# Squares of a norm added on Pool and VectorE, a margin in the order, and scores placed at the bank's border

### Which function is being tuned?

```python
def rmsnorm(x, g):
    inv = lax.rsqrt(jnp.mean(x * x, axis=-1, keepdims=True) + NORM_EPS)
    return x * inv * g

for i in range(DEPTH):
    hp = rmsnorm(xp, norm_mix_pre[i])
    mp = short_conv_mixer(hp, ...) if i == 0 else chunk_attention_prompt(hp, ...)
    xp = xp + rmsnorm(mp, norm_mix_post[i])
    fp = swiglu_ffn(rmsnorm(xp, norm_ffn_pre[i]), ffn_w_gate_up[i], ffn_w_down[i])
    xp = xp + rmsnorm(fp, norm_ffn_post[i])

def one_chunk(c):          # 64 queries read 576 keys: 512 before the chunk and its own 64
    s = q_c @ k_c.T * HEAD_DIM ** -0.5 + bias
    return softmax(s) @ v_c
```

### What does the change do?

Five things change. (1) `square_in` of the norm ahead of a sub-layer no longer feeds TensorE: the first square goes to `acc`, and the other seven are added to it by `add_in`, on the engine that `pick` names (Pool or VectorE, the last two on VectorE); `total` then issues one matmul with ones. (2) The additions of the norm behind a sub-layer go through the same `add_in`, and the additions of the residual use `pick` instead of taking turns. (3) The scheduler's start time of a TensorE request is its data's time plus 1.2 us, of a weight load plus 3.0 us, bounded below by the engine's clock. (4) The scores of a chunk start at column 64c of the two banks, so the previous tile's keys end at the bank's border and this tile's start there: two pairs of matmuls for each chunk instead of up to three. (5) No bank is held for the sum while the squares are made.

```diff
+PE_LATE = 1.2
+SP_LATE = 3.0
...
+        self.late = (PE_LATE if eng == "pe" else 0.0) if late is None else late
...
     def _start(self, req):
...
-        t = self.P.free[req.eng]
+        t = 0.0
...
-        return t
+        return max(t + req.late, self.P.free[req.eng])
...
-            yield Req(eng, scrk, keys, prio=-1)
+            yield Req(eng, scrk, keys, prio=-1, late=SP_LATE)
...
+    def pick(TW):
+
+        return "dve" if P.free["dve"] + dvec(TW) <= P.free["pool"] + 0.3 + TW * 0.0019 else "pool"
+
+    def add_in(S, n, t, TW, st, prio):
+
+        s = S.s
+        ac, sq = acc[s][:, 0:TW], Tt[t][:, 0:TW]
+        last = n == 7
+        yield Req("pool", cond=lambda: st["n"] == n - 1, prio=prio)
+        eng = "dve" if n >= 6 else pick(TW)
+        yield Req(eng, (("T", t), ("acc", s)), prio=prio)
+        out = accb[s][:, 0:TW] if last else ac
+        o = P.add(eng, lambda e: e.tensor_tensor(out=out, in0=ac, in1=sq, op=ALU.add),
+                  reads=(("T", t), ("acc", s)), writes=(("accb", s),) if last else (("acc", s),),
+                  cost=dvec(TW) if eng == "dve" else 0.3 + TW * 0.0019)
+        K.pools["T"].give(t, o.t1)
+        st["n"] = n
+
     def square_in(S, j, TW, st):
 
-        xa, xk = xv(S.s, j, TW)
+        s = S.s
+        xa, xk = xv(s, j, TW)
+        if j == 0:
+            yield Req("act", xk, (("acc", s),), prio=-10)
+            P.add("act", lambda e: e.activation(out=acc[s][:, 0:TW], in_=xa, func=AF.Square), reads=xk, writes=(("acc", s),), cost=actc(TW))
+            return
         t, = yield Req("act", xk, alloc=("T",), prio=-10)
-        sq = Tt[t][:, 0:TW // 2].bitcast(BF16)
+        sq = Tt[t][:, 0:TW]
         P.add("act", lambda e: e.activation(out=sq, in_=xa, func=AF.Square), reads=xk, writes=(("T", t),), cost=actc(TW))
-        if st["b"] is None:
-            st["b"], = yield Req("pe", (("T", t),), alloc=("D",), prio=-200) if st["b"] is None else (None,)
-        else:
-            yield Req("pe", (("T", t),), prio=-200)
-        b, n = st["b"], st["n"]
-        o = P.add("pe", lambda e: e.matmul(ps(b, 0, TW), lhsT=ones_bf[:], rhs=sq, start=(n == 0), stop=(n == 7)),
-                  reads=(("T", t), ("ones",)), writes=(pk(b),), cost=mmc(TW))
-        st["n"] += 1
-        K.pools["T"].give(t, o.t1)
+        yield from add_in(S, j, t, TW, st, -10)
+
+    def total(S, st, TW):
+
+        s = S.s
+        b, = yield Req("pe", (("accb", s),), alloc=("D",), cond=lambda: st["n"] == 7, prio=-200)
+        P.add("pe", lambda e: e.matmul(ps(b, 0, TW), lhsT=ones_bf[:], rhs=accb[s][:, 0:TW], start=True, stop=True),
+              reads=(("accb", s), ("ones",)), writes=(pk(b),), cost=mmc(TW))
+        return b
...
-            eng = "pool" if j % 2 else "dve"
+            eng = pick(TW)
...
+            c0 = 0 if first else 64 * c
...
-                out=st, in0=ps(bS, 0, nk), in1=BT[:, hp, 576 - nk:576], scale=-1.0, scalar=3.0e38,
+                out=st, in0=ps(bS, c0, c0 + nk), in1=BT[:, hp, 576 - nk:576], scale=-1.0, scalar=3.0e38,
...
-                        runs = [(prev, c * 64, 512 - c * 64, 0), (slot, 0, 64 * (c + 1), 512 - c * 64)]
-                        if c < 7:
-                            a, rest = runs
-                            cut = 512 - rest[3]
-                            runs = [a, (slot, 0, cut, rest[3])] if cut else [a]
-                            runs.append((slot, cut, rest[2] - cut, 512))
-                        else:
-                            runs = [runs[0], (slot, 0, 448, 64), (slot, 448, 64, 512)]
+                        runs = [(prev, c * 64, 512 - c * 64, c * 64), (slot, 0, 64 * (c + 1), 512)]
```

More of the change, by code:

```diff
@@ L170, with __init__ @@
 class Req:
-    __slots__ = ("eng", "rk", "wk", "alloc", "cond", "prio", "pieces")
-    def __init__(self, eng, rk=(), wk=(), alloc=(), cond=None, prio=0.0, pieces=()):
+    __slots__ = ("eng", "rk", "wk", "alloc", "cond", "prio", "pieces", "late")
+    def __init__(self, eng, rk=(), wk=(), alloc=(), cond=None, prio=0.0, pieces=(), late=None):
         self.eng = eng
@@ L577, in make_h @@
     def make_h(S, g, TW, st):
-        yield Req("act", cond=lambda: st["n"] == 8)
-        b = st["b"]
+        b = yield from total(S, st, TW)
         yield from rstd(S, b, TW)
@@ L591, in first_norm @@
     def first_norm(S, g, TW):
-        st = {"b": None, "n": 0}
-        st["b"], = yield Req("pe", xv(S.s, 0, TW)[1], alloc=("D",))
+        st = {"n": 0}
         for j in range(8):
@@ L618, in post_chain @@
         if n > 0:
[L619 to L627, removed]
+            yield from add_in(S, n, t, TW, st, -5)
     def resid(S, st, gnext, TW, final=None, k=1):
         s = S.s
-        b, = yield Req("pe", (("accb", s),), alloc=("D",), cond=lambda: st["n"] == 7, prio=-200)
-        P.add("pe", lambda e: e.matmul(ps(b, 0, TW), lhsT=ones_bf[:], rhs=accb[s][:, 0:TW], start=True, stop=True),
-              reads=(("accb", s), ("ones",)), writes=(pk(b),), cost=mmc(TW))
+        b = yield from total(S, st, TW)
         yield from rstd(S, b, TW, k)
-        st2 = {"b": None, "n": 0}
-        if gnext is not None:
-            st2["b"], = yield Req("pe", alloc=("D",), prio=-200)
+        st2 = {"n": 0}
         o = None
```

### Where does the old version spend its time?

One profiled execution on the slowest core, in us unless ns is written; L12 is line 12 of the kernel. 1 busy time (PEld: TensorE's weight loads), 2 busy tenths in 40 slices (PEclk: granted clock), 3 DMA queues, 4 the chain that ended last, 5 costly groups with the idle time before them and its releaser, 6 DMA issues.

```text
span 7208.0 us, 122547 instructions; the slowest of 8 cores (7163.7 to 7208.0 us)
## 1 busy us (share of the span) xinstructions
PE 6416.3 (89%) x35284; PEld 2935.0 (41%) x35284; DVE 3645.3 (51%) x7484; ACT 2494.3 (35%) x4931; POOL 1788.4 (25%) x3094
## 2 busy tenths in 40 slices
PE   7976799989998989988985798899889989899897
PEld 3433344434443434434452443344444434444343
DVE  4435355565454455555542445545654545555554
ACT  2234222443223432444232324324542244323441
POOL 2124211232113221233112213212331122212431
PEclk9987899989998999989997899999999999999998
DMA  9785955666544655567469646456664555545673
GB/s 220 196 179 119 177 184 169 166 148 170 178 142 134 160 156 169 157 151 185 152 218 184 197 146 162 129 173 159 152 175 155 170 138 150 160 166 149 158 173 113
DMA packets 906332, 1178.60 MB, mean 164 GB/s; under 512 B 650064, under 2 KB 651088, under 8 KB 904528
## 3 DMA queue, kind: packets, MB, share of 16 engines
q1 hardware_dynamic: 890992, 1109.27, 54.9%
q0 software_dynamic: 14688, 61.51, 5.6%
HBM read 979.25 MB, written 103.35 MB: 150 GB/s over the span
## 4 chain that ended last, share of the span: by engine, by line
PE 68%; DMA 10%; DVE 6%; issue 5%; ACT 4%; SPq 4%; POOL 2%; DVEq 0%; ACTq 0%; POOLq 0%
PE ps L545 63%; DMA sb_rB<-sb_rB 5%; DMA sb_rA<-sb_rA 4%; SPq L909 3%; PE ps L942 2%; PE ps L982 1%; DVE sb_mA L586 1%; PE ps L572 1%; DVE sb_mB L644 1%; ACT L556 1%; POOL sb_rB L901 1%; ACT sb_t L566 1%; DVE sb_mA L644 1%; DVE sb_t L882 1%; POOL sb_rA L901 1%
## 5 line engine op out<-in xcount | busy, mean ns | idle before, releaser
L545 PE MATMUL ps<-sb_mB,sb_wringB 128*128 128x512 bf16 (+1 forms) x9216 | 1926.3, 367 | 77.5 <-ACT sb_xB L1073 20.5
L545 PE MATMUL ps<-sb_mA,sb_wringA 128*128 128x512 bf16 x8192 | 1880.7, 384 | 69.3 <-DVE sb_mA L586 40.8
L545 PEld LDWEIGHTS ps<-sb_mB,sb_wringB 128*128 128x128 bf16 x9216 | 861.5, 99 | 1065.7 <-issue 142.7
L545 PEld LDWEIGHTS ps<-sb_mA,sb_wringA 128*128 128x128 bf16 x8192 | 786.1, 99 | 1033.0 <-issue 139.1
L545 PE MATMUL ps<-sb_rB,sb_wringB 128*128 128x512 bf16 (+1 forms) x4320 | 905.6, 368 | 11.7 <-DMA sb_wringB<-s_wdn 3.3
L686 ACT ACTIVATE sb_t<-ps 128x512 f32<-128x512 f32 (+1 forms) x748 | 430.1, 576 | 1358.3 <-PE ps L545 1327.1
L545 PE MATMUL ps<-sb_rA,sb_wringA 128*128 128x512 bf16 x3840 | 867.7, 382 | 19.1 <-DVE sb_rA L694 5.7
L688 DVE SCALAR_TENSOR_TENSOR sb_t<-sb_t,ps 128x512 f32<-128x512 f32 (+1 forms) x748 | 493.3, 662 | 768.8 <-ACT sb_t L686 761.4
L882 DVE CUSTOM_DVE_ANT_0 sb_t<-ps,sb_BT 128x576 f32<-128x576 f32 (+8 forms) x1024 | 668.7, 677 | 139.8 <-PE ps L942 131.0
L545 PEld LDWEIGHTS ps<-sb_rB,sb_wringB 128*128 128x128 bf16 x4320 | 406.3, 100 | 477.1 <-issue 42.1
L608 ACT ACTIVATE sb_t<-ps 128x512 f32<-128x512 f32 (+1 forms) x476 | 273.9, 576 | 868.4 <-PE ps L545 841.4
(11 more groups left out here) (121 smaller groups left out, 5433.1 us busy)
## 6 DMA issues: line engine op xcount, KB each, us to landing
sb_wringB<-s_wgu SPq DMA_DIRECT2D x396, 512.0 KB, 4.3
sb_wringA<-s_wgu SPq DMA_DIRECT2D x308, 512.0 KB, 4.6
sb_wringB<-s_wdn SPq DMA_DIRECT2D x144, 704.0 KB, 4.7
sb_wringA<-s_wdn SPq DMA_DIRECT2D x112, 704.0 KB, 4.7
sb_wringB<-s_win SPq DMA_DIRECT2D x108, 512.0 KB, 4.4
sb_wringA<-s_win SPq DMA_DIRECT2D x84, 512.0 KB, 4.5
sb_wringB<-s_wqk SPq DMA_DIRECT2D x72, 512.0 KB, 4.2
sb_wringA<-s_wqk SPq DMA_DIRECT2D x56, 512.0 KB, 4.3
```

The costliest lines, as they stand in the source:

```text
L545: P.add("pe", lambda e: [e.matmul(ps(b, 0, TW), lhsT=l, rhs=r, start=(k == 0), stop=(k == nk - 1)) for k, (l, r) in enumerate(ops)], reads ...
```

### How long did it take before?

| | before |
|---|---|
| device time, median of 3 | 7225.4 us |
| profiled execution, device time | 7209.57 us |
| span of its slowest core | 7208.0 us |
| spans of the eight cores | 7163.7 to 7208.0 us |
| granted TensorE clock, mean of that core | 0.942 |
| TensorE busy | 6416.3 us (89%) |
| VectorE busy | 3645.3 us (51%) |
| ScalarE busy | 2494.3 us (35%) |
| Pool busy | 1788.4 us (25%) |
| chain that ended last | TensorE 68%, DMA 10%, VectorE 6%, ScalarE 4% |

### Did it help?

Change in run time: +0.61%.

The changed kernel takes 0.6% longer: ratio 1.0061, 95% interval 1.0032 to 1.0090, that is 7267 us against 7217 to 7227 us (mean 7223 us).

The account below looks back on a forecast made before the run. The prediction took TensorE, 89% busy and running instructions in placed order, to bound the kernel. Its terms, 183 + 120 + 20 + 20 - 80 = 263 us, were trimmed to 235 us, giving 6990 us, range 6880 to 7130 us.

Parts of the forecast that it names:

- the strongest argument against itself: At every norm, longer additions and late softmax leave both tiles without ready dense work, 5 us at each of 68; 7240 us.
- TensorE's work gone: In the sums of squares, 68 matmuls taking 26 us replace 544 taking 209.6 us; 183 us of TensorE work saved.
- Idle time in front of the sums: Before TensorE's sums of squares, 60 to 80 us of 199.1 us idle stays; about 120 us gone.
- The longer norm exposed: Each of 68 norms ends some 3 us later, 200 us; the other tile's dense work covers most, 80 us stays exposed.
- The margins: In TensorE's order, margins cut waits for transposed probabilities, 103.4 us in stream B; 20 us gained, since they also delay ready work.
- The scores: In attention's scores, 1344 fewer short matmuls with the same columns, at 65 to 85 ns each; 20 us gained.

### Why was the prediction wrong?

The prediction was 6990 us, 235 us less than before; the kernel takes 7267 us, some 44 us more. The main cause is the additions of the squares on Pool and VectorE, together with the free choice of engine that came with them. With only them taken out of the changed kernel it takes about 7123 us, so they cost some 145 us: they take 112 us of work off TensorE and add 256 us of idle time (945 us in front of its instructions, against 689 us without them). The two margins in the order, which by themselves bring the kernel before from about 7228 to 7117 us, gain less than that, and the sum is a small loss.

The step that failed is the idle time. The forecast took 120 us of it away in front of the sums and gave 80 us back for the longer norm, 40 us less in all; the additions brought 256 us more. It had named the way in which this happens, a longer chain of additions with VectorE and Pool late for softmax, as the strongest argument against itself, at 5 us for each of 68 norms and an end at 7240 us. That is what the runs show; the sum went by the other view.

**TensorE's work gone: forecast 183 us, measured 112 us.** The forecast counted 385 ns of busy time for each of the 544 matmuls that sum squares. From the start of each to the start of the next, or to its own end where TensorE then stands idle, the sums take 187.6 us without the additions and 41.1 us with them: 146 us less for 476 fewer matmuls. Those in the middle of dense work take less than 250 ns (310 of the 544), the others stand next to a wait. The same count gives the 26592 dense matmuls 5689 us without and 5723 us with the additions, 34 us more; 888 of them start at the lower clock of 1.2 GHz in place of 761.

**Idle time in front of the sums: forecast 120 us gone, measured 22 us.** The idle time before both kinds of sums was 235.4 us; before the fewer sums of the changed kernel it is 213.5 us. With the margins and without the additions it is 177.9 us, so the additions made it longer. The forecast scaled the wait by the number of matmuls. But it is set by the time at which the norm's last square is summed, and eight matmuls that take the squares one by one finish right behind the last square. One matmul stands behind a row of seven additions, each of which waits for the one before, at about 0.68 us on VectorE and 1.27 us on Pool. In the timelines the time from the sum of one norm to the first dense matmul of the next sub-layer is 29.6 us on average without the additions and 32.2 us with them, near the 3 us that the forecast added to a norm.

**The longer norm exposed: forecast 80 us, measured more.** TensorE's idle time inside those stretches rose from 353 to 599 us when the additions were put in, nearly all of the 256 us. The forecast held that the other tile's dense work covers the norm. It does not where that tile is in attention: its softmax runs on the same VectorE, which now has 3936 us of work in place of 3644 us, and whose queue holds the norm's instructions first. The scores' waits for it rose from 83 to 139 us, and in one of them a row of norm instructions on VectorE held TensorE for 10.5 us. Only four of these were additions of squares and six were additions of the residual, of which the free choice of engine had moved 75 from Pool to VectorE over the whole kernel; what that choice costs by itself was not tested. With the additions ahead of a sub-layer cut to 8 columns, in the same order, the kernel fell by 105 us. With all additions made but no sum waiting for them it fell by 70 us. So waiting for the end of the row seems to be the larger part of that cost and the time taken from VectorE and Pool the smaller; the intervals, some 30 us on each figure, leave the shares open.

**The margins: forecast 20 us, measured 110 us alone.** The forecast looked at one wait, the transposed probabilities. The margins did help there (157 us in both streams, from 187.5 us), and as much in front of the sums of the squares (162 us, from 195.8 us). Together with the additions the same margins cost 45 us: without them the changed kernel takes 7223 us. With them TensorE's idle time is 44 us less in front of the sums and 14 us less in front of the matmuls with the values, but 72 us more in front of the scores and 29 us more in front of the dense matmuls. Why the margins move the waits there was not found.

**The scores: forecast 20 us, measured nothing in their own time.** The rows of the scores take 361.3 us with 3584 matmuls where they took 359.3 us with 4928. The time follows the columns, which did not change. Next to the margins alone the new place changed nothing (7117 us, and 7120 to 7126 us); with the additions and no margins the cores took some 40 us less with it. Its worth thus also hangs on the order, and the forecast had no term for that.

**What stays open.** Of the 145 us, 105 are the additions' time; with them short, some 40 us stay, in an order that was planned for long additions. That kernel's TensorE has 160 us more idle time than the one without additions, and less work. The free choice of engine, which it keeps, may hold a part of this and was not tested alone. With the distance of the tiles at 22 pieces instead of 23 the additions cost some 90 us and not 145, so some 55 us belong to how one order happens to fall. Which of its decisions these come from was not found. The order is made by a scheduler with its own clocks, and the end of its plan tells of this too: 7139 us for the kernel before, 7138 us for the changed one, 7090 us for the kernel before with the margins alone, 7083 us for the changed one without margins. By the plan itself the whole change was worth nothing; on the chip the kernels with full additions ran 130 to 140 us over their plan, those without them and with the margins 25 to 30 us.

### What carries over to other kernels?

Before moving small matmuls off TensorE, price those in the middle of a stream by the stream's pace, and ask why TensorE waits in front of the others: a wait for data does not shrink with the number of matmuls behind it. What replaces them lies in a row of dependent steps that ends later than the matmuls did. An engine that is only half busy is not free: ask what of the other tile stands behind the new work in its queue. In a kernel whose order is fixed by a greedy plan, test each part alone and in a second order, since parts gain alone and lose together, and 50 us can be the order's.

### What did the hardware show that was not expected?

**The clock falls in the long gaps, and the work after them pays.** The windows of the changed kernel around a 25.6 us and a 7.4 us gap (TensorE's busy time, then the granted clock, DMA share and GB/s):

```profile
4880.00:4908.00 28.00, 28.00 (x131) 1.00 0.41 133
4912.00:4937.00 25.00, 0.20 (x1) 0.54 0.00 1
4938.00:4948.00 10.00, 0.99 (x2) 0.50 0.00 0
4948.00:4956.00 8.00, 7.43 (x28) 0.77 0.14 38
4956.00:4964.00 8.00, 8.00 (x48) 1.00 0.25 93
```

TensorE's timeline on both sides of them:

```profile
4890.31 13.98 PE L548 MATMUL ps<-sb_rB,sb_wringB 128*128 128x512 bf16 x64
...
4937.82 0.59 PE L600 MATMUL ps<-sb_accbB,sb_ones_bf 128*128 128x512 bf16 x1 [25.62 <-DVE sb_accbB L577]
...
4948.57 3.65 PE L548 MATMUL ps<-sb_mA,sb_wringA 128*128 128x512 bf16 x9 [7.39 <-DVE sb_mA L612]
```

Before the gaps the clock is at 2.4 GHz and a matmul takes 218 ns (64 in 13.98 us); it is granted 0.50, 1.2 GHz, at their end, and the first nine matmuls behind take 406 ns each, 1.7 us lost. Estimated from this, the 22 more gaps over 7 us than without the additions (37 against 15) cost some 37 us beside their own length. The 34 us by which the same 26592 dense matmuls take longer with the additions agree with it. The mean granted clock is 0.931 with and 0.945 without the additions.

**VectorE and Pool hold each other up.** In the changed kernel, in each engine's own timeline:

```profile
1497.05 1.26 POOL L662 TENSOR_TENSOR sb_xB<-sb_xB,sb_mB 128x512 f32<-128x512 f32 x1
1497.48 1.38 DVE L662 TENSOR_TENSOR sb_xB<-sb_xB,sb_mB 128x512 f32<-128x512 f32 x1
...
1501.60 1.58 POOL L577 TENSOR_TENSOR sb_accB<-sb_accB,sb_t 128x512 f32<-128x512 f32 x1 [0.74 <-DVE sb_accB L577]
```

VectorE's addition, begun beside Pool's and with both inputs in SBUF, took 1.38 us in place of 0.69 us, while its multiplications, with one input in PSUM, kept to 0.68 us beside Pool's work. Pool's addition of squares, begun while an addition of VectorE ran, took 1.58 us in place of 1.27 us. The one that starts later pays, and about for as long as the other still runs: over this trace VectorE's additions of 512 columns that began with 0.4 to 0.6 us of an addition of Pool left took 0.98 us (median of 52), with 0.6 to 0.8 us left 1.26 us (82), with 1.0 to 1.2 us left 1.73 us (19). The Trainium skill says in "SBUF — State Buffer", section "Who interferes with whom", that a VectorE instruction with two inputs in SBUF contends with a GpSimd instruction that reads SBUF. By that rule an addition moved to either engine can slow the other; the trace agrees, with these lengths.
